# Mixer and mixture-of-experts layer: the big expert's activations are split between its first and second down piece

### What is the reference?

```python
def moe(h, w_router, b_router, w_gu, b_gu, w_down, b_down):
    logits = ht @ w_router + b_router
    top_val, top_idx = lax.top_k(logits, TOP_K)
    gate = jax.nn.softmax(top_val, axis=-1)
...
    def run_block(args):
        xblk, e = args
        hg = xblk @ w_gu[e] + b_gu[e]
        gt = jnp.minimum(hg[:, :D_FF], SWIGLU_LIMIT)
        up = jnp.clip(hg[:, D_FF:], -SWIGLU_LIMIT, SWIGLU_LIMIT)
        act = (up + 1.0) * gt * jax.nn.sigmoid(gt * SWIGLU_ALPHA)
        return act @ w_down[e] + b_down[e]
...
    y = jax.ops.segment_sum(yb[dest] * sg[:, None], st, num_segments=n_tok)
```

### What does the change do?

In the pair's instruction stream of ScalarE and of VectorE the call for the big expert's activations moves ahead by one piece: from behind the second down piece to between the first and the second. No instruction is added or removed, and the streams of TensorE, GpSimd and SyncE are as before. The block for experts with more tokens (`over_block`) is not touched.

```diff
@@ scalar, pair @@
                 sigmoid_gate(j * 2 + shift, D)
                 big_high(j, KC)
+                ae_high(j)
                 big_high(j, KC + 1)
-                ae_high(j)
                 if twin:
                     sigmoid_gate(j * 2 + 1, HALF)
                 big_high(j, KC + 2)
@@ vector, pair @@
                 big_swiglu(j * 2 + shift, j * UNITS)
                 big_low(j, KC)
+                ae_low(j)
                 big_low(j, KC + 1)
-                ae_low(j)
                 if twin:
                     twin_swiglu(j)
                 big_low(j, KC + 2)
```

### What does the profiler show before the change?

How to read it: one execution, slowest core, us unless ns; L and a number is a source line. 1 busy time by engine, 2 the same in 40 slices (tenths; PEclk the granted TensorE clock), 3 DMA queues, 4 the chain that set the end, 5 groups by cost and what they waited for, 6 DMA issues and landing times.

```text
span 1766.8 us, 20204 instructions
## 1 busy us (share of the span) xinstructions
PE 1605.3 (91%) x7099; PEld 1108.6 (63%) x7099; DVE 1162.9 (66%) x1165; ACT 698.4 (40%) x650; POOL 255.0 (14%) x338
## 2 busy tenths in 40 slices
PE   2999999999999967999999999999999999999890
PEld 1788888887778645655655646655457556566550
DVE  5788888888778786645655655553555565555645
ACT  3222222223362253634634544441434434534531
POOL 0000000000011403212312302311022112113200
PEclk8899999999999969999999999999999999999995
DMA  7233333324437946999999999997799999999985
GB/s 289 83 98 106 95 95 95 95 77 137 135 113 237 355 194 226 412 422 403 404 412 410 404 409 416 407 391 270 316 413 405 398 420 401 403 421 399 400 369 241
DMA packets 169991, 520.24 MB, mean 294 GB/s; under 512 B 13467, under 2 KB 105627, under 8 KB 118747
## 3 DMA queue, kind: packets, MB, share of 16 engines
q1 hardware_dynamic: 158012, 486.13, 70.9%
q0 software_dynamic: 11936, 33.57, 5.2%
HBM read 509.42 MB, written 19.14 MB: 299 GB/s over the span
## 4 chain that ended last, share of the span: by engine, by line
PE 67%; DMA 12%; DVE 10%; issue 7%; ACT 4%; POOL 0%; SPq 0%; DVEq 0%; ACTq 0%; POOLq 0%
PE ps L1763 27%; PE ps L1775 10%; PE ps L1606 8%; PE ps L1608 8%; PE ps L1607 8%; DMA craw<-in_w_down_dram 7%; ACT csplit L684 2%; DVE csplit L1132 1%; DMA ada_ring<-in_ada_w_dram 1%; DVE ae L1234 1%; PE ps L1790 1%; DVE acc L876 1%; DVE rows L1017 1%; DMA craw<-in_w_gu_dram 1%; DMA prow<-in_cf_conv_dram 1%
## 5 line engine op out<-in xcount | busy, mean ns | idle before, releaser
L1132 DVE TENSOR_TENSOR csplit<-craw,csplit 128x2048 fp32r<-128x2048 f32 x192 | 437.6, 2291 | 332.2 <-ACT csplit L684 331.9
L684 ACT ACTIVATE csplit<-craw 128x2048 fp32r<-128x2048 f32 x192 | 367.3, 1913 | 339.3 <-DMA craw<-in_w_down_dram 147.4
L1763 PE MATMUL ps<-csplit,xe 128*128 128x512 f32 x1536 | 353.5, 390 | 0.0
L1763 PEld LDWEIGHTS ps<-csplit,xe 128*128 128x128 f32 x1536 | 287.9, 188 | 65.8 <-DVE csplit L1132 3.2
L1763 PE MATMUL ps<-csplit,ae 128*128 128x512 f32 x768 | 203.1, 421 | 36.9 <-DVE ae L1234 36.9
L1606 PE MATMUL ps<-hT,split 128*128 128x512 f32 x576 | 227.5, 395 | 2.5 <-DVE hT L891 2.5
L1775 PE MATMUL ps<-craw,xs 128*64 128x512 f32 x1024 | 226.8, 596 | 0.0
L1607 PE MATMUL ps<-hT,split 128*128 128x512 f32 x576 | 225.3, 391 | 0.0
L1608 PE MATMUL ps<-hT,split 128*128 128x512 f32 x576 | 225.2, 391 | 0.0
L1763 PEld LDWEIGHTS ps<-csplit,ae 128*128 128x128 f32 x768 | 152.3, 203 | 75.3 <-issue 42.5
L911 DVE SCALAR_TENSOR_TENSOR cv<-v,pcol,cv 128x512 f32<-128x512 f32 x240 | 180.3, 751 | 7.3
(11 more groups left out here) (324 smaller groups left out, 1604.4 us busy)
## 6 DMA issues: line engine op xcount, KB each, us to landing
craw<-in_w_gu_dram SPq DMA_DIRECT2D x256, 1024.0 KB, 13.9
craw<-in_w_down_dram SPq DMA_DIRECT2D x128, 1024.0 KB, 10.5
raw<-in_w_in_dram SPq DMA_DIRECT2D x72, 512.0 KB, 3.9
ada_ring<-in_ada_w_dram POOLq DMA_DIRECT2D x32, 512.0 KB, 5.9
ada<-in_ada_w_dram SPq DMA_DIRECT2D x8, 1024.0 KB, 23.5
yt<-y_rows SPq DMA_DIRECT2D x8, 1024.0 KB, 11.9
raw<-in_sc_out_dram SPq DMA_DIRECT2D x8, 512.0 KB, 4.9
raw<-in_cf_out_dram SPq DMA_DIRECT2D x8, 512.0 KB, 3.6
```

The costliest lines, as they stand in the source:

```text
L684: act.activation(csplit[q][:, 0, :], craw[slot][:, :], ACT.Copy).then_inc(c_hi, 1)
L1132: dve.tensor_tensor(csplit[q][:, 1, :], craw[slot][:, :], csplit[q][:, 0, :].bitcast(F32), ALU.subtract).then_inc(c_lo, 1)
L1763: last = pe.matmul(ps[:, b, :], stand[:, a, k, :], csplit[q][:, w, col:col + HALF], start=False, stop=(end and a == 1))
```

### What were the times without the change?

| | before |
|---|---|
| time, median of 3 runs | 1768.3 us (1767.29 to 1769.99) |
| profiled execution, its own time | 1768.57 us |
| its span | 1766.8 us |
| TensorE (PE) busy | 1605.3 us, 91% |
| VectorE (DVE) busy | 1162.9 us, 66% |
| ScalarE (ACT) busy | 698.4 us, 40% |
| moved by DMA | 520.24 MB, mean 294 GB/s |
| mean granted TensorE clock | 0.96 |

### Did it help?

The kernel now needs 0.72% more time.

The kernel with the change takes 1783.05 us (median of 4 runs, 1779.74 to 1784.54), the kernel before 1769.07 us (4 runs): 1.0072 times as long, 95% interval 1.0056 to 1.0089. It is slower by 0.7%; the medians are 14 us apart. The profiled execution took 1779.74 us, its span is 1778.0 us, 11.2 us more than before.

The account below looks back on a forecast made before the run. It took the DMA rate, about 420 GB/s, as the limit on gains from removing TensorE's wait: 1.1 us for 13 pairs, 14 us, plus about 1 us once, 15 us in all, giving 1753 us, range 1740 to 1765 us.

Parts of the forecast that it names:

- these 2.4 us: Ahead of the first down unit in each pair: with activations split sooner, TensorE starts the down units 2.3 to 2.4 us earlier.
- 1.1 us of them: Per pair of experts: the part of the earlier start taken as won, 14 us over 13 pairs.
- the next need of TensorE only for the second down piece: Second down piece: split some 1.1 us later, but the first down unit keeps TensorE 7.31 us, so nothing is lost.
- the 15 us of the sum: Whole kernel: 14 us from 13 pairs plus about 1 us once for the shorter lag behind the last transfer.
- the 1 us put down once for the end: End of the kernel: about 1 us won once by the shorter lag behind the last transfer.
- 64 us less 62.1 is 1.9, not 1.7: DMA per pair: 64 us now, 62.1 us at 420 GB/s throughout, so at most 1.7 us a pair can be won.
- The way to the other side that was named: Second piece's slot free 1.1 us later: if each pair's loads slip, 15 pairs cost 17 us, 1785 us; slower 0.03.
- its dip: DMA behind the middle of a pair: falls from about 420 to 261 to 404 GB/s in six slices, partly small packets.

### Why was the prediction wrong?

**The cause of the measured outcome.** TensorE has some 3 us to spare in each pair of experts, and three waits follow each other: for the big expert's split activations, for the small expert's activations out of VectorE, and for ScalarE's copy of their transposes. The change took 33.1 us out of the first wait and put 38.2 us into the second. Behind an idle time of 3.3 us (before) or 3.65 us (after) the granted clock was 0.50, the 1.2 GHz level. Before, that fell on the first two down units (7.31 us instead of 5.76), while VectorE was the later one anyhow; now it falls on the third unit (4.58 us instead of 3.00), where only the third wait is left to hide it, and it hid 0.5 us at most in the pairs that kept their speed. So the small down units end later, the slots that they free are loaded later, and the DMA falls to 164 GB/s there in its lowest slice (279 in the same stretch of the kernel before). It was shown by keeping TensorE busy in the new wait with 12 matmuls whose result nobody uses: 1772.02 us instead of 1783.05, at 1.0015 of the kernel before instead of 1.0072. Twelve matmuls of the same size in the old wait of the kernel before gave 0.9999, nothing. So the low clock was free there and costs about 11 of the 14 us here. Single pairs agree: in a pair in which the clock stayed up behind the moved wait (3.61 us), the small down units began at 793.57 us in both kernels; in one in which it fell (behind 3.47 us), they began 1.7 us later than in the kernel before.

The Trainium skill, TensorE: Matmul & The Clock Gate, in its part on the HAM clock gate, says that the throttled clock is the resting state and that activity releases it; its section on HAM oscillation has a loop in which every tile's wait for a transfer brings the low clock back. The traces agree, but not for every pair: the clock fell in 9 of the 16 pairs before and in 11 after, here behind waits for VectorE. With 12 matmuls in the moved wait the granted clock was 1.00 from 715 to 1700 us, and with the waits of a pair cut to 1.55 us at most its units ran at their full speed.

**What held.** The first wait was read rightly: it was set by the order on ScalarE and VectorE, the activations came right behind the first piece, and from the end of the big expert's projections to the first down unit the time went from 19.6 us (1302.49 to 1322.08) to 16.8 us (1306.30 to 1323.06), 2.8 us where 2.3 to 2.4 were forecast (0.3 us of it because the first down piece landed sooner).

**The step that failed.** The forecast took these 2.4 us as won for the pair, with only the DMA's rate as a limit, and kept 1.1 us of them. It looked at the next need of TensorE only for the second down piece, and there took 7.31 us for one down unit; it was two, 24 matmuls and partly at low clock. The next wait, for the small expert's activations, was not put beside it. VectorE had them at 1329.00 and TensorE came at 1329.39. The work from the first piece to there is the same in either order (14.9 us from ScalarE's start on that piece, before and after), so the most that the change could win ahead of this wait was 0.4 us in such a pair, not 2.4; in seven pairs TensorE already waited there in the kernel before, 11.1 us in all. The wait behind it, for ScalarE's copy, was met by 0.1 us. So the 15 us of the sum were not there to be won by this change.

**The term that was left out.** The sum had no price for where TensorE idles. The kernel before showed it, in a granted clock of 0.50 behind its wait. In the new place it cost 1.6 us on the third unit of most pairs and about 11 us of the time. Two smaller terms: the 1 us put down once for the end had nothing to come from, as TensorE did not wait for the activations in the last pair before; and 64 us less 62.1 is 1.9, not 1.7, which moves nothing.

**The way to the other side that was named.** It was the slot of the second down piece, free 1.1 us later, which would hold back each pair's loads, at 1785 us. The time was near by luck, the mechanism was not this one: with that slot as late, two more slots later still, and 12 unused matmuls in TensorE's wait, the kernel took 1767.62 us, 0.9992 of the kernel before. In the kernel after itself the DMA went on at 421 GB/s behind that slot's load, which came 0.7 us later; what slipped and left a gap were the loads behind the small down units, 1.1 us later.

**The DMA as the limit.** That the rate could fill its dip and that about 420 GB/s were to be had was right, but not by this change. With the small expert's activation function taken ahead of the third piece and its copy taken ahead of the next expert's first piece, besides the change, the kernel took 1753.08 us, 0.9911, and moved 421 GB/s over 715 to 1000 us where the kernel before moved 409. With the change and the early activation function but the copy left in place it was 1777.25 us, since the idle time then stood at the third wait, with the low clock (5.35 us instead of 3.65) on the units that free the slots. That the forecast figure is the same 1753 us is chance; it was for one move of three.

**Left open.** Of the some 18 us that the low clock takes on the third units of 11 pairs, 11 us showed up in the time; the rest is put down to the third wait (3.4 us in all with the unused matmuls in, 1.2 us without) and to transfers that catch up. That split was not measured. With these matmuls the changed kernel stays 0.15% above the kernel before, interval 0.01% to 0.30%; this remainder was not traced to a cause. Why the clock fell in some pairs and not in others with as long an idle time is open as well. The copy moved by itself, or with the change alone, was not run, so it is argued and not shown that all three moves are needed for the 1753.08 us.

### What carries over to other kernels?

Before a wait is removed, follow the waiting engine to its next waits and write down by how much each of them is met: where the next is met by 0.4 us, that is what the change can win, and of waits that stand close together, moving one only hands the idle time to the next. Where TensorE must idle some 3 us in every round, its place matters as well as its length, since the low clock often came behind it. It cost nothing ahead of work whose end another engine set anyhow, and 0.4 to 0.6% of the time where no later wait could hide it: ahead of the third down unit, or of the small down units, whose end frees the slots for the next transfers.

### What did the runs show of the hardware?

- More work made a kernel faster: 12 matmuls with an unused result, in a wait of 3.65 us, took 11 us off 1783 us (1.0015 of the kernel before instead of 1.0072).
- The clock was at 0.50 behind idle times of 3.65 us (third down unit 4.58 us instead of 3.00), of 3.26 us (two down units 7.31 instead of 5.76), of 3.04 us (16 matmuls of the small expert 5.35 us instead of 3.65) and, in the kernel before with the early activation function, of 2.77 us (two down units 7.34 us). Behind idle times of 1.55, 1.41 and 0.69 us, TensorE's next down units took their full-speed times.
- The length of the idle time alone did not decide it. In the kernel after, the third unit took 3.00 us behind 3.61 us and 4.58 us behind 3.47; in the kernel before, two down units took 5.76 us behind 2.50 us and 7.37 us behind 2.62.
